# Sixteen 32x32 array tiles in place of four 64x64 for the weighted sums of V rows, and early projections in the query banks

### What does this kernel compute?

```python
def peer_ffn(h, wq, keys, u_tab, v_tab):
    def one_block(tb):                       # 128 tokens
        q = (tb @ wq).reshape(TOKEN_BLOCK, PEER_HEADS, 2, D_KEY // 2)
        s = jnp.einsum('thsd,hskd->thsk', q, keys)
        v_half, i_half = lax.top_k(s, PEER_TOPK)
        ...
        gate = jax.nn.softmax(top_s.astype(jnp.float32), axis=-1).astype(tb.dtype)
        ue = jnp.take(u_tab, eidx, axis=0)
        ve = jnp.take(v_tab, eidx, axis=0)
        act = jax.nn.gelu(jnp.einsum('td,ted->te', tb, ue)) * gate
        return jnp.einsum('te,ted->td', act, ve)
```

### What was edited?

`TILE` becomes 32, so the products of weights and V rows are 16 array tiles of 32x32, each giving 256 of the 1024 columns. PSUM of the sums takes one bank for each of 4 row groups and uses half of it (4 banks in place of 2), `add_tile` moves 16 pieces of 32x256 in place of 4 of 64x512, and the diagonal matrix has 32 columns in place of 64. For the two banks the early projections give up their own PSUM and use those of the queries and scores; the early gates use `psT` alone, and ScalarE takes them block by block in place of two blocks at a time.

```diff
--- before.py
+++ after.py
@@ -23,7 +23,7 @@
 U32 = mybir.dt.uint32
 
 P = 128
-TILE = 64
+TILE = 32
 D = 1024
 DC = D // P
 NTILE = P // TILE
@@ -875,7 +875,6 @@
             keys = early.space[:, 2 * KEYS * HEADS * DC :].rearrange("p (s n) -> p s n", n=KEYS)
             EW = m.sb("EW", [P, 2, DC, P])
             ess = m.sb("ess", [P, 2 * ETILES])
-            psA = m.ps("psA", [P, 2, 512])
             ew_in = [m.sem(f"ew_in{r}") for r in range(2)]
             eA, eIX = ([early.G[:, 4 * n + i, ELAT:SEQ] for i in range(4)] for n in range(2))
             spare = [early.raw[:, i, PAD + ELAT : PAD + SEQ] for i in range(7)]
@@ -914,7 +913,7 @@
         psT = m.ps("psT", [P, D])
         psq = m.ps("psq", [P, 2, 2, KEYS])
         psS = m.ps("psS", [P, 2, 2, KEYS])
-        psY = m.ps("psY", [P, NTILE, PART])
+        psY = m.ps("psY", [P, NTILE, 512])
 
         wq0_in, wq1_in, keys_in = (m.sem(x) for x in ("wq0_in", "wq1_in", "keys_in"))
         mod2_in, g2_in, g2b_in = m.sem("mod2_in"), m.sem("g2_in"), m.sem("g2b_in")
@@ -961,12 +960,8 @@
         def early_ends(n):
             return BLOCK_AT + DC * (n + 1) if n < RB else BLOCK_AT + DC * RB + DC // 2 * (n - RB + 1)
 
-        def early_gates(b):
-
-            if b % 2 == 0:
-                return [psT[:, CTX * a : CTX * (a + 1)] for a in range(4)]
-            flat = [p[:].rearrange("p a b k -> p (a b k)") for p in (psq, psS)]
-            return [flat[a // 2][:, CTX * (a % 2) : CTX * (a % 2 + 1)] for a in range(4)]
+        psA = [p[:].rearrange("p a b k -> p (a b k)") for p in (psq, psS)]
+        early_gates = [psT[:, CTX * a : CTX * (a + 1)] for a in range(4)]
 
         def early_unit(u):
 
@@ -1124,28 +1119,29 @@
                             act.wait_ge(eblock, n + 1)
                             if n < RB:
                                 act.wait_ge(epad, 1)
-                                nc.scalar.copy(early.rawc[:, n, PAD : PAD + CTX], psA[:, n % 2, 0:CTX])
+                                nc.scalar.copy(early.rawc[:, n, PAD : PAD + CTX], psA[n % 2][:, 0:CTX])
                                 nc.scalar.copy(
-                                    early.raw[:, n, PAD : PAD + ELAT], psA[:, n % 2, CTX : CTX + ELAT]
+                                    early.raw[:, n, PAD : PAD + ELAT], psA[n % 2][:, CTX : CTX + ELAT]
                                 ).then_inc(etaken, 1)
                             else:
                                 nc.scalar.activation(
-                                    early.G[:, n - RB, 0:ELAT], psA[:, n % 2, 0:ELAT], ACT.Gelu_apprx_tanh
+                                    early.G[:, n - RB, 0:ELAT], psA[n % 2][:, 0:ELAT], ACT.Gelu_apprx_tanh
                                 ).then_inc(etaken, 1)
 
+                    for b in range(RB):
+                        if s == early_ends(b) + 12:
+                            if b >= 2 and b % 2 == 0:
+                                act.wait_ge(escanned, 2 * b)
+                            act.wait_ge(eri_ready, b + 1)
+                            for d in range(2):
+                                i = 2 * (b % 2) + d
+                                for k, (dst, col) in enumerate(((eA[i], early.ba), (eIX[i], early.bx))):
+                                    nc.scalar.activation(
+                                        dst, early_gates[2 * k + d], ACT.Sigmoid, bias=col[:, d, b : b + 1]
+                                    ).then_inc(eri_taken, 1)
                     for q in range(RB // 2):
                         at = early_ends(2 * q + 1) + 12
                         if s == at:
-                            if q:
-                                act.wait_ge(escanned, 4 * q)
-                            for b in (2 * q, 2 * q + 1):
-                                act.wait_ge(eri_ready, b + 1)
-                                for d in range(2):
-                                    i = 2 * (b % 2) + d
-                                    for k, (dst, col) in enumerate(((eA[i], early.ba), (eIX[i], early.bx))):
-                                        nc.scalar.activation(
-                                            dst, early_gates(b)[2 * k + d], ACT.Sigmoid, bias=col[:, d, b : b + 1]
-                                        ).then_inc(eri_taken, 1)
                             act.wait_ge(eri_taken, 8 * (q + 1))
                             for i in range(4):
                                 b, d = early_unit(4 * q + i)
@@ -1300,7 +1296,7 @@
                             held, cols = slice(TILE * c, TILE * c + TILE), slice(PART * c, PART * c + PART)
                             st.did(
                                 nc.vector.tensor_tensor(
-                                    tmp[rows, cols], psY[held, i, :], g2[held, cols], ALU.mult
+                                    tmp[rows, cols], psY[held, i, 0:PART], g2[held, cols], ALU.mult
                                 )
                             )
                     st.settle()
@@ -1465,12 +1461,15 @@
                         if k0 == 0:
                             pe.wait_ge(ehT_ready, ETILES)
                             pe.wait_ge(ew_in[n % 2], 16 * (n // 2 + 1))
+                            if n == 0:
+                                pe.wait_ge(q_copied, NWORK)
+                                pe.wait_ge(s_copied, NWORK)
                             if n >= 2:
                                 pe.wait_ge(etaken, n - 1)
                         a0, a1 = (0, ETILES * P) if n < RB else (CTX, ETILES * P)
                         for c in range(k0, k0 + steps):
                             ins = nc.tensor.matmul(
-                                psA[:, n % 2, 0 : a1 - a0], EW[:, n % 2, c, :], early.hT[:, c, a0:a1],
+                                psA[n % 2][:, 0 : a1 - a0], EW[:, n % 2, c, :], early.hT[:, c, a0:a1],
                                 start=(c == 0), stop=(c == DC - 1),
                             )
                         if k0 + steps == DC:
@@ -1481,12 +1480,9 @@
                             pe.wait_ge(egate_in[b % 2], 16 * (b // 2 + 1))
                             if b == 0:
                                 pe.wait_ge(ehT_ready, ETILES)
-                            if b == 1:
-                                pe.wait_ge(q_copied, NWORK)
-                                pe.wait_ge(s_copied, NWORK)
-                            if b >= 2:
-                                pe.wait_ge(eri_taken, 4 * (b - 1))
-                            for a, out_ in enumerate(early_gates(b)):
+                            if b:
+                                pe.wait_ge(eri_taken, 4 * b)
+                            for a, out_ in enumerate(early_gates):
                                 ins = nc.tensor.matmul(
                                     out_, early.gates[:, b % 2, a, :], early.rawc[:, b, 0:CTX], start=True, stop=True
                                 )
@@ -1518,7 +1514,7 @@
                                 for i in range(NTILE):
                                     rows = slice(TILE * i, TILE * i + TILE)
                                     ins = nc.tensor.matmul(
-                                        psY[held, i, :], diag[rows, g % DIAGS, :],
+                                        psY[held, i, 0:PART], diag[rows, g % DIAGS, :],
                                         UV[rows, g % RING, D + PART * c : D + PART * c + PART],
                                         start=(hd == 0 and k == 0), stop=(hd == HEADS - 1 and k == TOPK - 1),
                                     )
```

### What did one profiled run look like?

One profiled execution on the slowest core, in us unless ns is written; L12 is line 12 of the kernel. 1 busy time (PEld: TensorE's weight loads), 2 busy tenths in 40 slices (PEclk: granted clock), 3 DMA queues, 4 the chain that ended last, 5 costly groups with the idle time before them and its releaser, 6 DMA issues. The chain is left out here.

```text
span 4082.0 us, 45601 instructions
## 1 busy us (share of the span) xinstructions
PE 2787.6 (68%) x15856; PEld 1167.7 (29%) x15856; DVE 2599.0 (64%) x5943; ACT 1269.3 (31%) x4042; POOL 1511.4 (37%) x1284
## 2 busy tenths in 40 slices
PE   2998966766566656666678875886776666666554
PEld 0565433322222222223222322633332222222111
DVE  1155268876676676677856654647887667666444
ACT  1122033332322322323335632623333222222222
POOL 0000034444444444444444442004444444444443
PEclk7998978878887888888899997987977787878777
DMA  8215099999999999999999997319999999999998
GB/s 336 76 70 214 21 393 421 411 412 421 421 420 420 420 412 417 419 421 411 419 420 391 419 421 317 119 74 414 418 413 410 421 419 411 419 421 418 421 421 341
DMA packets 220743, 1475.90 MB, mean 362 GB/s; under 512 B 28928, under 2 KB 31232, under 8 KB 54624
## 3 DMA queue, kind: packets, MB, share of 16 engines
q0 software_dynamic: 184320, 1342.26, 79.5%
q1 hardware_dynamic: 36192, 130.73, 8.4%
HBM read 1470.70 MB, written 2.20 MB: 361 GB/s over the span
## 5 line engine op out<-in xcount | busy, mean ns | idle before, releaser
L1027 POOL DMA_INDIRECT peer_UV<-in_peer_uv,peer_experts x1280 | 1511.2, 1181 | 2538.4 <-PE peer_psY L1520 1625.3
L1520 PE MATMUL peer_psY<-peer_UV,peer_diag 64*64 64x512 f32 x10240 | 1657.1, 770 | 1101.7 <-ACT peer_diag L1085 1065.7
L1379 DVE CUSTOM_DVE_ANT_0 peer_UV<-peer_UV,peer_h 128x1024 f32<-128x1024 f32 x1280 | 1563.8, 1224 | 969.2 <-DMA peer_UV<-in_peer_uv,peer_experts 966.6
L1520 PEld LDWEIGHTS peer_psY<-peer_UV,peer_diag 64*64 64x64 f32 x10240 | 384.9, 158 | 2177.1 <-ACT peer_diag L1085 1714.9
L1067 ACT ACTIVATE peer_act_out<-peer_dots 128x2 f32<-128x2 f32 x640 | 130.4, 204 | 2008.0 <-DVE peer_dots L1379 2007.6
L1085 ACT ACTIVATE peer_diag<-all_fold,peer_wgt 128x64 f32<-128x64 f32 x1280 | 375.4, 340 | 20.9
L1075 ACT ACTIVATE peer_wgt<-peer_act_out,peer_gate 128x1 f32<-128x1 f32 x1280 | 307.1, 286 | 21.5
L1434 PEld LDWEIGHTS peer_psq<-peer_hT,early_space 128*128 128x128 f32 x1536 | 190.0, 205 | 67.9 <-issue 56.8
L1434 PE MATMUL peer_psq<-peer_hT,early_space 128*128 128x128 f32 x1536 | 199.1, 291 | 10.2 <-DMA early_space<-in_peer_wq 8.4
L1434 PEld LDWEIGHTS peer_psq<-peer_hT,peer_wq 128*128 128x128 f32 x1024 | 129.1, 208 | 51.7 <-issue 39.9
L1434 PE MATMUL peer_psq<-peer_hT,peer_wq 128*128 128x128 f32 x1024 | 135.1, 295 | 12.0 <-DMA peer_wq<-in_peer_wq 10.7
(11 more groups left out here) (231 smaller groups left out, 2384.8 us busy)
## 6 DMA issues: line engine op xcount, KB each, us to landing
mod_W<-in_mod_wT SPq DMA_DIRECT2D x12, 2048.0 KB, 23.6
ab_WB<-in_mod_wT SPq DMA_DIRECT2D x48, 512.0 KB, 5.5
peer_UV<-in_peer_uv,peer_experts POOLq DMA_INDIRECT x1280, 11.1
peer_EW<-in_rg_w_inT SPq DMA_DIRECT2D x20, 512.0 KB, 7.8
early_space<-in_rg_w_inT SPq DMA_DIRECT2D x20, 512.0 KB, 3.5
early_space<-in_peer_wq SPq DMA_DIRECT2D x1, 7168.0 KB, 25.0
peer_wq<-in_peer_wq SPq DMA_DIRECT2D x1, 7168.0 KB, 25.1
ab_WA<-in_ab_w_in SPq DMA_DIRECT2D x1, 4096.0 KB, 17.7
```

The lines of the kernel that those rows point to most:

```text
L1027: pool.indirect_dma_start(UV[:, g % RING, :], None, uv_tab, bass.IndirectOffsetOnAxis(ap=experts[:, j % 2, s : s + 1], axis=0)).then_inc(u ...
L1379: nc.vector.tensor_tensor_reduce(UV[:, r, 0:D], UV[:, r, 0:D], h[:, j % 2, :], 1.0, 0.0, ALU.mult, ALU.add, dots[:, g % DOTS : g % DOTS + ...
L1520: ins = nc.tensor.matmul(psY[held, i, :], diag[rows, g % DIAGS, :], UV[rows, g % RING, D + PART * c : D + PART * c + PART], start=(hd == 0 ...
```

### What were the times without the change?

| | |
|---|---|
| time, median of 3 (lowest, highest) | 4086.68 us (4085.39, 4088.76) |
| the profiled execution: time, span | 4083.75 us, 4082.0 us |
| mean granted TensorE clock | 0.841 |
| busy: TensorE, VectorE, ScalarE, GpSimd | 68%, 64%, 31%, 37% |
| HBM read | 1470.70 MB, 361 GB/s over the span |
| chain that ended last: DMA of expert rows, TensorE, VectorE, ScalarE | 17%, 7%, 6%, 2% |

### What was expected?

Table-row transfers were taken to bound the expert stages, with DMA always busy. 4086.7 - 3.6 + 9.3 + 8.2 + 12 = 4113, less a few us hidden, gave 4108 us, 8 times in 10 between 4084 and 4170.

### What happened to the run time?

The kernel now needs 2.0% more time.

The changed kernel takes 4166.88 us (median of 4 runs, 4164.15 to 4171.11) against 4086.03 us before: a ratio of 1.0198, interval 1.018 to 1.0216, 81 us slower.

A forecast was written before the change was run, and what follows sets the result against it.

The forecast's parts named there:

- TensorE's saving is worth little: Expert-stage slots: TensorE time saved is idle except at stage ends; half of 3.60 us saved, two ends give back about 3.6 us.
- Instruction traffic: Whole kernel: 61,000 more TensorE instructions of 64 bytes put 3.9 MB more on the saturated DMA, plus 9.3 us.
- Moves at the stage ends: Two stage ends: 16 VectorE operations of 256 columns take 6.9 us against 2.8, plus 8.2 us on both.
- Moves at the inner boundaries: Eight inner tile boundaries: TensorE and GpSimd already wait, DMA just stays full; 1.5 us each, 12 us.
- The early part: Early gates in one bank set add little; ScalarE waits for scans of the same slots at four places; no size given.
- The rival that TensorE would be limited by issue or fetch of its 64 instructions a slot: Slots at the low clock: TensorE would need above 2.49 us each, costing 100 us or more; no separate chance given.
- The rival that buffers freed sooner would bring slow stretches to 420 GB/s: Stretches at 394 GB/s: ring buffers freed sooner, transfers queue deeper, kernel takes 4065 us; chance of faster 0.11.

### Why the prediction had the side right and the size wrong

The prediction said 4108 us, 21 us slower, and the kernel took 4166.88, 81 us slower. The main cause is that the change puts more instructions and more waits around transfers that have no slack, and saves only TensorE time that was idle. Run alone, the finer products cost 28 us (4110.29 against 4082.1), the finer moves 30 us (4112.52 against 4082.1), and the new order of the early part 14 us (4096.18 against 4082.1). All three in one kernel with the 64x64 array tiles kept cost 62 us (4147.31 against 4084.99), which leaves about 17 us for the 32x32 shape and the order of its moves. The measured time lies inside the stated range, but near its upper edge, and no sum in the prediction led there: four terms were too small or missing, instructions by 19 us, moves by 10, the early part by 14 and the shape by 17.

- **TensorE's saving is worth little: right.** TensorE's pair of slots fell from 1.95 to 1.49 us at full clock and from 3.69 to 2.38 at the low one, while transfers need 5 us a pair. Inside the tile that was measured DMA stayed at full share in both kernels. At the kernel's end the last pair fell from 3.60 to 2.40 us, 1.2 us where 1.8 was forecast.
- **Instruction traffic: right cause, a third of the size.** This is the term that missed by most. The bytes were right (3.9 MB), but they were priced at the rate of the row transfers: 9.3 us. Cutting each 64x64 product in four, which adds about as many instructions (60,000) and leaves columns, moves and early part as they were, cost 28 us. A fetch packet of 16 KB holds its DMA engine 1.07 us, 3.4 times the 0.314 us of an 8 KB row packet for twice the bytes, and in that kernel the row packets take 0.35% longer. In one tile these two are 1.4 and 1.0 us, and the tile's slots took 2.3 us more; over the kernel they are 15.6 and 9.8 us of the 26.0 between the profiled executions. DMA stayed full, so this is time of its engines. Whether the row packets are slower for the fetches or for the weight loads, of which there are four times as many, was not separated. The Trainium skill, Runtime: NRT & Kernel Launch, section Instruction fetch mechanics, says that each engine's instructions are streamed in blocks of 16 KiB (256 instructions) and that the cost of crossing a block is mostly hidden. The trace agrees for the queue that carries TensorE's instructions, whose packets are of 16,384 bytes; those of the other instruction queue are of 8,192. TensorE's own time shows little of it (1.98 us a pair with the products cut in four, 1.95 before), but DMA that is already full pays for it.
- **Moves at the stage ends: right at the kernel's end.** An operation on 256 columns took 0.42 us (0.43 forecast), 16 of them 7.2 us at the end of the kernel against 2.8 before. Between the two stages the changed kernel lost 8.0 us, more than the 4.4 of its moves; the rest was not explained. The Trainium skill, VectorE: DVE Perf Modes, section The TRN2 errata, has a fixed cost for each VectorE instruction with a source in SBUF, and advises tiles of 512 elements and more. The trace agrees for these moves, which read PSUM and SBUF: half the columns took 0.42 us where the whole took 0.688.
- **Moves at the inner boundaries: the step that was mis-sized.** The prediction read that DMA "just stays full" through a gap of 5.61 us in GpSimd's issues and still counted only 1.5 us for 4.1 us more. With only the moves cut in 16 the gap was 7.91 us, DMA fell to 0.84 of its time, and a boundary cost 3.0 us for 3.4 us of added moves (6.28 us in place of 2.85). In the changed kernel the gap was 9.25 us and a boundary cost 3.7 us for 4.4 us (7.20 us). Slack that is just used up has to be counted as none.
- **The early part: the step that failed.** The prediction saw that ScalarE would wait for scans of the same slots at four places and called it little. With the early part changed alone ScalarE waited 27.3 us there. Every weight of every slot goes through ScalarE, so the buffers were freed late: DMA's share over that tile fell from 1.01 to 0.99, and the last tile of the first stage with the boundary before it grew by 13.3 us. With those gates moved four slots later in that kernel, and nothing else changed, it took 4080.38 us against 4084.99: the 14 us were gone. So neither the sharing of banks nor the single bank set of the gates cost time, only the place of that wait in ScalarE's order.
- **The 32x32 shape: not in the sum.** About 17 us (7 to 27) separate the changed kernel from the one with all three parts and 64x64 tiles. Some 10 us lie inside the tiles: the row packets take 317.0 ns in the changed kernel against 315.8, which over the 14,200 row packets of a tile and 16 engines is 1.1 us a tile. Why they take longer is open. Some 5 us lie at the boundaries, and there the 16 moves are not the same: in the changed kernel each goes to other rows of PSUM than the last and the 16 take 7.20 us, in the other kernel every second one stays on the same rows, overlaps the one before, and the 16 take 6.28. That difference of 0.9 us, for boundaries 0.8 us longer, fits, but the order was not tried alone. The clock fell as well: 0.62 in a tile where it was 0.83, which is more time at 1.2 GHz in place of 2.4. What it cost, and what the 5 us between the stages are, was not separated.
- **The rival that TensorE would be limited by issue or fetch of its 64 instructions a slot: no.** TensorE took 0.75 us a slot at full clock and 1.2 us at the low one, both below the 2.5 us of the transfers.
- **The rival that buffers freed sooner would bring slow stretches to 420 GB/s: no.** Around a tile boundary of the changed kernel DMA moved 346 and 351 GB/s in two stretches of 15 us where the kernel before moved 415 and 384, and inside a tile 416 where it had moved 420.

### What carries over to other kernels?

Where DMA is full, as in the slots of this kernel, time saved on another engine is worth nothing, and added instructions cost more than their bytes suggest: 60,000 of them cost 28 us here, three times the 9 us of their bytes. Before work is moved in an in-order engine's program, count how many slots ahead of it the work is that it will wait for; four waits of up to 7 us on the engine that every slot passes through cost 14 us in the total, and four slots later they were free. Where a gap in the issues just leaves a queue full, every microsecond added to it should be priced whole.

### What did the runs show of the hardware that was not expected?

A fetch of 16 KB of instructions held a DMA engine for 1.07 us, 15 GB/s, where a row packet of 8 KB took 0.314 us, 26 GB/s, and row packets took 0.35% longer in the kernel with more such fetches and more weight loads. Beside a stream of semaphore waits on SyncE, row packets took 6% longer (334.8 ns against 314.8) and slots 10% longer, with only 0.3 MB more fetched in a tile. Sixteen VectorE moves of 32x256 out of PSUM took 6.28 us when every second one stayed on the rows of the one before, and 7.20 us when each went to other rows, though one took 0.42 us in both. TensorE's granted clock was lower with 32x32 array tiles than with 64x64 ones for the same sums: 0.703 against 0.841 over the kernel, and 0.841 with the 64x64 products cut into about as many instructions. TensorE was busy 61% of the span with 32x32 tiles, 68% with the others.
